# Turning h, q and k by DMA instead of TensorE in a hybrid retention block

### Which function is being tuned?

```python
h = rms_norm(x, g_mixer[i])                       # x: (16, 4096, 1024)
proj = jnp.einsum('bsd,de->bse', h, w_in[i])      # 1024 -> 8192
q, k, v, ret_gate, su, sv, sgu_gate, merge_ret, merge_sgu = jnp.split(proj, split_at, axis=-1)
q = rotary(q.reshape(b, s, RET_HEADS, RET_QK_DIM))
k = rotary(k.reshape(b, s, RET_HEADS, RET_QK_DIM))
ret = retention(q, k, v.reshape(b, s, RET_HEADS, RET_V_DIM))   # chunks of 128, running state
ret = unit_norm(ret, GN_EPS).reshape(b, s, RET_WIDTH) * jax.nn.silu(ret_gate)
sgu = spatial_gating(jax.nn.gelu(su, approximate=False), jax.nn.gelu(sv, approximate=False),
                     sgu_ws[i], sgu_bs[i]) * jax.nn.silu(sgu_gate)
merged = (jax.nn.sigmoid(merge_ret) * jnp.einsum('bse,ed->bsd', ret, w_ret_out[i])
          + jax.nn.sigmoid(merge_sgu) * jnp.einsum('bse,ed->bsd', sgu, w_sgu_out[i]))
x = x + jnp.einsum('bsd,de->bse', merged, w_out[i])
ple_gate = jax.nn.sigmoid(jnp.einsum('bsd,de->bse', rms_norm(x, g_ple[i]), w_ple_gate[i]))
x = x + ple_gate * jnp.einsum('bsp,pd->bsd', p[i], w_ple_proj[i])   # p: (1, 16, 4096, 256)
return rms_norm(x, g_final)
```

### What does the change do?

From the second supertile on, h is turned by a transposing DMA from SBUF to SBUF, issued by ScalarE's queue; eight VectorE instructions (`h_gain`) then multiply hT by the gain in place, in the os/or stage. The rotated q and k are turned in the same way, issued behind the sv evictions, and `qx` computes the scaled q from qkT. p comes already turned from the host, one 512 KB load per supertile. SyncE asks for the next supertile's x rows four weight blocks sooner, ScalarE's squares of them move into the rg stage, and GpSimd's rstd of them stands ahead of those of the retention. The banks are dealt out anew without the groups that are gone.

```diff
@@ TensorE
             def d_tr(s, c):
...
                 transposes(("dt", s, c), hp_x1(s, c), 8)
-                i = 4 * s + c
-                h.wait_ge(p_in[i % 3], 16 * (i // 3 + 1))
-                transposes(("pt", s, c), Pb[:, i % 3], 2)
...
                 for c in range(NCH):
-                    h.wait_ge(*evac("at", s, c))
+                    if s == 0:
+                        h.wait_ge(*evac("at", s, c))
+                    elif c == 0:
+                        h.wait_ge(h_scaled, 8 * s)
...
-                for c in range(NCH):
-                    h.wait_ge(rope_done, 4 * s + c + 1)
-                    transposes(("qt", s, c), hp_rot(s, c), 8)
...
                 for c in range(NCH):
-                    h.wait_ge(*evac("qt", s, c))
+                    h.wait_ge(tr_q[c], 16 * (s + 1))
+                    h.wait_ge(qx_done, 4 * s + c + 1)
...
                     outp_r(s, dt)
-                    if nxt and i in (1, 3, 5):
-                        a_tr(s + 1, i // 2)
-                if nxt:
-                    a_tr(s + 1, 3)
@@ ScalarE
+            def turn_h(s, c):
+                h.wait_ge(a_h, 4 * s + c + 1)
+                if s >= 2 and c == 0:
+                    h.wait_ge(*full("mg", s - 2, 1, 7))
+                h.dma_start_transpose(out=hTv(s)[:, :, chunk(c)], in_=hp_h(s, c)).then_inc(tr_h[c], 16)
+
+            def turn_qk(s, c):
+                h.wait_ge(rope_done, 4 * s + c + 1)
+                if s > 0 and c == 0:
+                    h.wait_ge(*full("rr", s - 1, 3, 1))
+                h.dma_start_transpose(out=qkT[:, :, chunk(c)], in_=hp_rot(s, c)).then_inc(tr_q[c], 16)
...
                         evict(("sv", s, c, hf), Fp[:, c, half(hf)], AF.Gelu)
+                    for n in ((0, 1), (2,), (3,), ())[c]:
+                        turn_qk(s, n)
...
                         evict(("rg", s, c, hf), rg[:, c, half(hf)], AF.Silu)
+                    if nxt:
+                        a_sq(s + 1, c)
...
                 if nxt:
-                    for c in range(NCH):
-                        a_sq(s + 1, c)
-                    for c in range(NCH):
+                    a_cp(s + 1, 0)
+                    for c in range(1, NCH):
                         a_cp(s + 1, c)
+                        turn_h(s + 1, c - 1)
+                    turn_h(s + 1, NCH - 1)
@@ VectorE
-            def qk_tr(s, c):
-                k, _ = U[("qt", s, c)]
-                tp = v3(bank[k][:].bitcast(BF16), 8, 128)
-                h.wait_ge(*full("qt", s, c))
-                h.tensor_copy(out=qkT[:, :, chunk(c)], in_=tp)
-                h.tensor_tensor(out=qxT[:, :, chunk(c)], in0=tp[:, 0:4, :], in1=XIm, op=ALU.mult).then_inc(bank_evac[k], 1)
+            def qx(s, c):
+
+                if c == 0 and s > 0:
+                    h.wait_ge(*full("rr", s - 1, 3, 1))
+                h.wait_ge(tr_q[c], 16 * (s + 1))
+                h.tensor_tensor(out=qxT[:, :, chunk(c)], in0=qkT[:, 0:4, chunk(c)], in1=XIm, op=ALU.mult).then_inc(qx_done, 1)
+
+            def h_gain(s, kt):
+
+                if kt == 0:
+                    for c in range(NCH):
+                        h.wait_ge(tr_h[c], 16 * s)
+                h.tensor_scalar(out=hTv(s)[:, kt, :], in0=hTv(s)[:, kt, :], scalar1=GMIX[:, kt:kt + 1], scalar2=None,
+                                op0=ALU.mult).then_inc(h_scaled, 1)
...
                     or_(s, i + 2, dt)
-                    if nxt and i in (1, 3, 5):
-                        a_tr(s + 1, i // 2)
-                if nxt:
-                    a_tr(s + 1, 3)
+                    if nxt and i in (1, 2, 3, 4):
+                        h_gain(s + 1, 2 * i - 2)
+                        h_gain(s + 1, 2 * i - 1)
@@ GpSimd
+            def load_p(s):
+                if s > 0:
+                    h.wait_ge(*full("ep", s - 1, 3, 1))
+                h.dma_start(out=PT[:], in_=pT_d[s, :, :, :]).then_inc(p_in, 16)
@@ SyncE
             for s in range(nst):
-                release(12)
+                release(8)
                 if s + 1 < nst:
                     for c in range(NCH):
                         load_x(s + 1, c)
-                release(4)
+                release(8)
@@ the host
-    ps = p.reshape(N_CORES, TOK, PLE)
+    ps = np.ascontiguousarray(p.reshape(N_CORES, NST, ST, 2, 128).transpose(0, 1, 4, 3, 2))
```

More of the change, by code:

```diff
@@ L67, in psum_groups @@
             take(("sg", s, dt))
-        for c in range(NCH):
-            take(("qt", s, c))
         for dt in range(8):
@@ L99, in psum_groups @@
             take(("or", s, dt))
[L100 to L103, removed]
         for kind, c in (("d", 0), ("d", 1), ("t", 0), ("d", 2), ("t", 1), ("d", 3), ("t", 2), ("e", 0),
@@ L110, in psum_groups @@
                 take(("dt", s, c))
-                take(("pt", s, c))
             else:
@@ L155, in build_program @@
     x_d = nc.dram_tensor("x", [TOK, D], F32, kind="ExternalInput").ap()
-    p_d = nc.dram_tensor("p", [TOK, PLE], F32, kind="ExternalInput").ap()
+    pT_d = nc.dram_tensor("pT", [NST, 128, 2, ST], F32, kind="ExternalInput").ap()
     wall_d = nc.dram_tensor("wall", [NBLK, 128, 8, 512], F32, kind="ExternalInput").ap()
@@ L205, in build_program @@
         H1T = sb("h1T", [128, 3, 1024], BF16)
-        Pb = sb("pb", [128, 3, 256], BF16)
-        PT = sb("pT", [128, 3, 256], BF16)
+        PT = sb("pT_sb", [128, 2, ST], BF16)
         CS = sb("cs", [128, 2, 768], F32)
@@ L226, in build_program @@
         xr_out = sems("xr_out", 4)
-        p_in = sems("p_in", 3)
+        p_in = sem("p_in")
+        tr_h, tr_q = sems("tr_h", 4), sems("tr_q", 4)
         cs_in = sems("cs_in", 2)
@@ L247, in build_program @@
         merged_done, xo_done = sem("merged_done"), sem("xo_done")
+        h_scaled, qx_done = sem("h_scaled"), sem("qx_done")
         def full(*name):
@@ L427, in e_st @@
                 h1 = v3(H1T[:, i % 3], 8, 128)
-                pt = v3(PT[:, i % 3], 2, 128)
                 h.wait_ge(*evac("dt", s, c))
-                h.wait_ge(*evac("pt", s, c))
+                if c == 0:
+                    h.wait_ge(p_in, 16 * (s + 1))
                 for hf in range(2):
@@ L442, in e_st @@
                     for k2 in range(2):
-                        ins = h.matmul(o, lhsT=pt[:, k2, :], rhs=wpp[:, k2, half(hf)], start=(k2 == 0), stop=(k2 == 1))
+                        ins = h.matmul(o, lhsT=PT[:, k2, chunk(c)], rhs=wpp[:, k2, half(hf)], start=(k2 == 0), stop=(k2 == 1))
                     done(ins, "ep", s, c, hf)
@@ L649, in a_tr @@
                 h.wait_ge(*full("at", s, c))
-                if s >= 2 and c == 0:
-                    h.wait_ge(*full("mg", s - 2, 1, 7))
                 h.tensor_tensor(out=hTv(s)[:, :, chunk(c)], in0=v3(bank[k][:].bitcast(BF16), 8, 128),
@@ L813, in d_tr @@
                                 in1=GPLE.unsqueeze(2).to_broadcast([128, 8, 128]), op=ALU.mult).then_inc(bank_evac[k], 1)
-                k, _ = U[("pt", s, c)]
-                h.wait_ge(*full("pt", s, c))
-                h.tensor_copy(out=v3(PT[:, i % 3], 2, 128), in_=v3(bank[k][:].bitcast(BF16)[:, 0:256], 2, 128)).then_inc(bank_evac[k], 1)
             def est(s, c):
@@ L856, in _ @@
                 for c in range(NCH):
-                    qk_tr(s, c)
+                    qx(s, c)
                 for dt in range(8):
@@ L969, in _ @@
                     h.memset(state_bf[:], 0.0).then_inc(state_zero, 1)
+                if nxt:
+                    for c in range(NCH):
+                        rstd(st_a[:, c], "a", s + 1, c, a_rstd)
                 for c in range(NCH):
@@ L974, in _ @@
                     release(s, 1)
[L975 to L979, removed]
+                load_p(s)
                 release(s, 4)
@@ L982, in _ @@
                     rstd(st_d[:, c], "d", s, c, d_rstd)
-                    if c == 1:
-                        load_p(s, 3)
                 est(s, 0)
@@ L1133 @@
     xs = x.reshape(N_CORES, TOK, D)
-    ps = p.reshape(N_CORES, TOK, PLE)
+    ps = np.ascontiguousarray(p.reshape(N_CORES, NST, ST, 2, 128).transpose(0, 1, 4, 3, 2))
     in_maps = []
     for i in range(N_CORES):
-        in_maps.append({"x": xs[i], "p": ps[i], "wall": wall, "wpp": wpp, "cpack": cpack, "wspack": wspack, "cstab": cstab,
+        in_maps.append({"x": xs[i], "pT": ps[i], "wall": wall, "wpp": wpp, "cpack": cpack, "wspack": wspack, "cstab": cstab,
                         "ident": ident, "bs2": bs2})
```

### What does the profiler show before the change?

The page is one execution under the profiler, slowest core; times in us unless marked ns, Lnnn a source line. Parts: engine busy times, 40 slices in busy tenths (PEclk is TensorE's granted clock), DMA queues, the critical chain, the costliest instruction groups (busy, mean ns, idle before and its releaser), DMA issues.

```text
span 3260.5 us, 50561 instructions; the slowest of 8 cores (3250.2 to 3260.5 us)
## 1 busy us (share of the span) xinstructions
PE 3083.2 (95%) x16384; PEld 1489.9 (46%) x16384; DVE 1810.7 (56%) x3654; ACT 1015.7 (31%) x1584; POOL 577.3 (18%) x868
## 2 busy tenths in 40 slices
PE   3888999999999999999999999999999999999997
PEld 1343444444444444444444444444444444444453
DVE  3155465564647546465564646556475464646645
ACT  1222333323333332332323323332333323323331
POOL 1012022130201202012130211303012130211302
PEclk9989999999999999999999999999999999999999
DMA  7998444544435444444544445444354544445433
GB/s 178 213 226 224 169 149 155 188 170 157 163 141 188 174 166 161 154 165 155 188 168 148 171 142 189 169 156 175 139 180 155 176 168 160 156 152 184 166 117 120
DMA packets 98752, 544.46 MB, mean 167 GB/s; under 512 B 11074, under 2 KB 19266, under 8 KB 46148
## 3 DMA queue, kind: packets, MB, share of 16 engines
q1 hardware_dynamic: 76324, 477.74, 41.2%
q0 software_dynamic: 22176, 63.48, 9.0%
HBM read 512.37 MB, written 58.72 MB: 175 GB/s over the span
## 4 chain that ended last, share of the span: by engine, by line
PE 75%; DVE 9%; issue 6%; DMA 6%; POOL 3%; ACT 1%; DVEq 0%; SPq 0%; POOLq 0%; ACTq 0%
PE bank L343 39%; PE bank L335 15%; PE bank L414 6%; PE bank L437 5%; PE bank L349 3%; DMA ring<-wall 2%; DVE Hp L677 2%; DMA Xr<-x 2%; POOL Xr L934 1%; DVE Fp L673 1%; PE bank L479 1%; PE bank L477 1%; DVE F L824 1%; DVE Fp L674 1%; DMA Fp<-x 1%
## 5 line engine op out<-in xcount | busy, mean ns | idle before, releaser
L335 PE MATMUL bank<-ring,hT 128*128 128x512 bf16 x4096 | 929.0, 388 | 31.5 <-DVE Fp L674 23.7
L343 PE MATMUL bank<-hT,ring 128*128 128x512 bf16 x4096 | 899.8, 380 | 7.8 <-DMA ring<-wall 7.8
L335 PEld LDWEIGHTS bank<-ring,hT 128*128 128x128 bf16 x4096 | 405.2, 100 | 546.2 <-issue 99.2
L343 PEld LDWEIGHTS bank<-hT,ring 128*128 128x128 bf16 x4096 | 398.6, 98 | 479.7 <-issue 12.7
L542 ACT ACTIVATE junk<-Xr 128x1024 bf16<-128x1024 f32 x128 | 134.9, 1054 | 581.7 <-DVE Xr L804 499.3
L973 POOL TENSOR_TENSOR st_rs<-st_rs,mh 128x4 f32<-128x4 f32 x64 | 64.8, 1012 | 1267.9 <-DVE st_rs L747 1267.9
L717 DVE TENSOR_TENSOR Bp<-bank,cpk 128x512 bf16<-128x512 f32 x64 | 42.4, 683 | 432.4 <-PE bank L359 432.4
L343 PE MATMUL bank<-retT,ring 128*128 128x512 bf16 x1024 | 237.5, 380 | 21.9 <-ACT retT L579 21.9
L414 PE MATMUL bank<-ring,mergedT 128*128 128x512 bf16 x1024 | 231.8, 382 | 22.2 <-DVE mergedT L796 16.2
L437 PE MATMUL bank<-ring,h1T 128*128 128x512 bf16 x1024 | 243.3, 381 | 0.0
L343 PE MATMUL bank<-gu,ring 128*128 128x512 bf16 x1024 | 238.4, 381 | 2.4 <-DMA ring<-wall 2.4
(11 more groups left out here) (85 smaller groups left out, 3403.2 us busy)
## 6 DMA issues: line engine op xcount, KB each, us to landing
ring<-wsc SPq DMA_DIRECT2D x360, 1024.0 KB, 6.3
Fp<-x SPq DMA_DIRECT2D x64, 512.0 KB, 11.9
Xr<-x SPq DMA_DIRECT2D x64, 512.0 KB, 9.2
out<-Xr POOLq DMA_DIRECT2D x64, 512.0 KB, 5.0
ring<-wall POOLq DMA_DIRECT2D x24, 1024.0 KB, 19.5
wsc<-ring SPq DMA_DIRECT2D x24, 1024.0 KB, 17.8
cs<-cstab SPq DMA_DIRECT2D x16, 384.0 KB, 9.2
pb<-p POOLq DMA_DIRECT2D x64, 64.0 KB, 3.8
```

The lines of the kernel that those rows point to most:

```text
L335: ins = h.matmul(o, lhsT=hv[:, kt, chunk(c)], rhs=w[:, kt, :], start=(kt == 0), stop=(kt == 7))
L343: ins = h.matmul(o, lhsT=w[:, kt, chunk(m)], rhs=src[:, kt, :], start=(kt == 0), stop=(kt == 7))
```

### How long did it take before?

| | before |
|---|---|
| time, median of 3 runs | 3263.52 us (3260.94 to 3263.58) |
| the profiled execution: its time, span of its slowest core | 3262.07 us, 3260.5 us |
| TensorE matmul busy, instructions | 3083.2 us (95%), 16384 |
| TensorE's granted clock, mean of the slowest core | 0.980 |
| VectorE, ScalarE, GpSimd busy | 56%, 31%, 18% |
| share of TensorE in the chain that ended last | 75% |
| TensorE transposing h, q, k and the retention output (line 349, 2048 instructions), p (128) | 147.5 us busy for the 2048, 220 ns each |
| DMA: moved, mean | 544.46 MB, 167 GB/s |
| four row loads issued by SyncE in a row | 2.13 us |

### What did the forecast say?

TensorE, busy 95% of the span, was taken to bound the kernel; some 63 us of transposes off it, with 18 us coming back through late h, gave 3218 us, range 3195 to 3310 us.

### Did it help?

Run time went up by 1.7%.

The changed kernel takes 3317.27 us in the median of 4 runs (3311.96 to 3319.59), against 3262.23 us before (3260.91 to 3263.58): a ratio of 1.0166, 95% interval 1.0149 to 1.0184. It is slower by 1.7%.

What follows compares the result with a forecast made beforehand.

Steps and rivals of the forecast that it cites:

- TensorE bounds the kernel: Where the change acts, TensorE is busy 95% of the span and waits for others only in short pieces.
- some 63 us of transposes leave it: Transposes of h, q and k, and p leave in-order TensorE: 1.8 x 15 + 1.8 x 16 + 0.45 x 16 us.
- q and k have slack: Rotated q and k are ready early and used only after the v and rg stages; no cost was put on them.
- the last h lands 13 to 15 us after ScalarE's last transpose copy: Each next supertile's h: copy ends at 1414.7, last transfer asked for near 1421, landing near 1428 to 1430.
- VectorE has some 4 us of idle time: Up to the last merged tile, VectorE had some 4 us idle against standing still 3 to 5 us for h.
- 1.2 of the 4.1 us per supertile are lost again: VectorE's wait for late h gives back up to 2 us per supertile; 1.2 us taken, 18 us in all.
- The terms of the landing: For h: ScalarE issues like SyncE's, four in 2.13 us, then plain transfers' landing of 6.3 to 9.2 us.
- a turn lands 6.3 to 9.2 us after its issue: The turned h was priced with the landing time of plain transfers, 6.3 to 9.2 us after issue.
- the early x rows are harmless: The prediction had ScalarE's squares moved ahead and put no cost on the x rows they need.
- The way to a slower kernel: Costly transposing DMA, last h near 1438: merged tiles held some 8 us in 15 supertiles, about 3320 us; slower by over 0.2%: 0.38.

Runs made afterwards that it cites:

- the run with the gains later: Changed kernel with second supertile's h on TensorE, first supertile's x rows late again, and VectorE's h gains moved some 20 us later: 3234.5 us, ratio 0.9919.

### Why was the prediction wrong?

The main cause of the measured outcome: h of the second supertile is turned by DMA while the first supertile's weight traffic fills the DMA engines, and the prediction priced every turn like a plain transfer at the run's median. The four transfers of that h took 9.8 to 59.3 us to land, where those from 500 us on took 3.1 to 18.9 us; VectorE, which works in order, stood 64.8 us in front of its gain, TensorE waited 63.0 us for the merged tiles (the sums of the two branches, which VectorE makes and d reads) behind it, and the first supertile grew from 253 to 317 us. With this one h turned by TensorE again and all else as changed, the kernel took 3254.1 us in place of 3317.3.

Point by point:

- That TensorE bounds the kernel and that some 63 us of transposes leave it: right. Its busy time fell by 57 us, 1120 instructions went, and a supertile after the first takes 193.8 us in the median where it took 196.8. Supertiles at a mean granted clock of 1.00 take 190.6 us where they took 193.8.
- That q and k have slack: right. No wait of an engine for a turned q or k stands among the trace's; they landed in 8.4 us in the median and 27.7 us at most, and are needed a good 60 us after they are asked for.
- That the last h lands 13 to 15 us after ScalarE's last transpose copy, that VectorE has some 4 us of idle time to take up the delay, and that 1.2 of the 4.1 us per supertile are lost again: the idle time was right, the loss came near for another reason. In the quiet supertile shown, h landed 10.7 us after the copy and VectorE waited 0.26 us for it; waits of VectorE up to 3.2 us did not reach TensorE at all. TensorE's wait for the merged tiles grew by 0.9 us, from 0.95 to 1.85 us, because the 16 transposes that had filled this time were gone: it was 1.85 us too in the kernel before where there was no next h to turn, and in the kernel with the residual rows asked for earlier, where no engine waits for a turned h. The prediction put this loss at nothing, so the near agreement is luck. The terms of the landing were mis-sized in opposite ways: an issue took 1.25 us, not the 0.53 us of a row load of SyncE, but in that supertile the landing took 3.2 to 5.1 us, not 6.3 to 9.2.
- That a turn lands 6.3 to 9.2 us after its issue, in each of 15 supertiles: this step failed. The figures are the median landing of the weight loads of the bf16 copy, which exist from the second supertile on (360 of them), and a median over 64 row loads. Neither tells of the first supertile, and neither is a turn. Three of the four turns of the second supertile's h took 43.9 to 59.3 us. The page before showed that the stretch is crowded: the DMA row of its slices begins 7998 and falls to 4 and 5 after, and the first-supertile transfers took 17.8 and 19.5 us. TensorE had gone through it with 23 us of waits for weight blocks in all; an h that VectorE wants within a few us of its issue was new there.
- That the early x rows are harmless was not said but taken for granted. In the first supertile they landed after 33.8 us, and ScalarE's square, now in front of the rg evictions, held TensorE for 24.7 us. With the old place in the first supertile alone the kernel took 3291.5 us, some 26 us less. With h of the second supertile on TensorE, the old place made the first supertile 7 us shorter (254.4 us for 261.7), and the whole kernel's time did not differ measurably.
- The way to a slower kernel was named with its mechanism (a late h, VectorE holding the merged tiles), but as about 8 us in each of 15 supertiles, for about 3320 us. That this sum comes so near the measured time is chance: 63 us fell in one supertile. The upper end of the range, 3310 us, left it out, although the total was stated.
- The rest of the expected gain went in later supertiles. On the slowest core TensorE's waits for merged tiles outside the first supertile came to 57 us in 15 places, up to 15.4 us at once, against 16.2 us in 16 before (15.2 in the same 15). Of the 42 us more, some 13 come from the gone transposes (0.9 us in 14 places), the other 29 from late h. With h of the second supertile on TensorE, the x rows late again in the first, and the residual rows asked for ahead of the v and rg weight blocks, all cores waited 29 us in all, h landed within 5.2 us on the slowest core, and the kernel took 3236.5 us, a ratio of 0.9893 (0.9839 to 0.9948) to before. The 14 later supertiles then sum to 2705.2 us, against 2745.9 us before: 41 us, where the prediction had 45 us for the whole kernel; some 5 us of it go again in the stretch behind the last start (202.5 us in the median, 196.9 before), whose cause is open.

Shown, then: the place of the 63 us, and what removes it; that the x rows add some 22 us beside it; that the residual rows make later h late. Argued only: why the turns take as long as 59 us there. Not run: a kernel that turns h of the second supertile by DMA with less weight traffic beside it, so that the full engines as the reason of those 59 us rest on the DMA rows of that stretch (9.18 MB in 60 us against 14.79 MB before, weight blocks landing after 33 to 37 us) and not on an edit. The turns are themselves part of that crowd: in a later supertile of the kernel with the residual rows ahead, with nothing but weight blocks beside them, two turns of q and k took 18.0 and 28.2 us and a block 21.5 us, where two turns just ahead took 3.2 and 3.4 us (last section). So a turn was slow without the first supertile's traffic too, and so was what passed beside it; no edit tested which of the two slows the other.

### What carries over to other kernels?

When work moves from a busy engine to DMA, look for the stretch where the DMA engines are fullest and give the new transfer its own landing time there; a median over the run hides the start, where weights are loaded. A transfer with a deadline must not be asked for right behind megabytes that have none: moving the latter ahead was enough here from the third supertile's h on; that of the second stayed on TensorE. And where an in-order engine waits for a transfer, count what stands behind it: 65 us on VectorE became 63 us on TensorE, although the merged tiles that TensorE waited for owe nothing to the turned data. Count, too, what the work that you take away had covered: here the removed transposes had filled 0.9 us of a wait in each supertile.

### What did the runs show of the hardware?

The issuing of turns is held up itself where the engines are full: the issue of one turn took 1.25 us in quiet stretches and up to 33.2 us in the first supertile, and ScalarE's next instruction waited behind it (5.08 us in the timeline above).

A turned megabyte costs the DMA engines more than a plain one. In the run with the residual rows ahead, two stretches of the slowest core have only one kind in flight: four turns of h from 1409 to 1417.6 us, and two weight blocks from 1431.5 to 1440 us:

```profile
q10 hardware_dynamic: 4224, 1.05, 65.7%
...
q1 hardware_dynamic: 288, 2.10, 64.2%
```

In 8.6 and 8.5 us the same share of the engines moved half the bytes as turns: packets took 86 us of engine time per MB for the turns and 42 us for the plain transfers. The turns went in packets of 256 bytes, the blocks mostly in packets of 8192, and no run separates the turning from the size of the packets. The Trainium skill, "Advanced Engine Details and Errata", section "X-Bar Transpose (TRN2)", says that transpose DMAs are as fast as regular ones. By the engines' time this case shows otherwise, and the measurement decides; by landing a turn of 0.25 MB was quick when alone (3.1 us).

Side by side, both kinds were slower. From 1490 to 1525 us of the same core, with four turns of q and k among weight blocks (queues, then the landing of the four turns):

```profile
q1 hardware_dynamic: 567, 4.16, 64.0%
q10 hardware_dynamic: 4224, 1.05, 38.8%
...
DMA to landing us min/median/max: 3.2/10.7/28.2
```

That is 207 us of engine time per MB for the turns and 86 us for the plain transfers, 2.4 and 2.1 times what each took alone. From 245 to 305 us of the changed kernel, with the first supertile's traffic, it is 670 us for the turns and 71 us for the plain transfers of q1.

The spread of the cores that stayed came for the most part from TensorE's clock. In the run with the gains later, core 3 ended at 3193.2 us with a mean clock of 0.987 and core 6 at 3233.6 us with 0.975. The mix stage of one supertile, core 3 first, then core 6, then the start of core 6's v stage (us, busy time of the engines, granted clock, DMA share, GB/s):

```profile
1696.50:1701.80 5.30, 5.30 (x42) 2.53 (x41) 4.21 (x8) 0.60 (x1) 0.00 (x0) 1.00 0.70 193
...
1719.40:1725.80 6.40, 6.40 (x42) 2.97 (x42) 5.43 (x10) 0.60 (x1) 0.00 (x0) 0.77 0.63 187
...
1725.80:1728.50 2.70, 2.70 (x9) 1.04 (x8) 2.19 (x4) 0.00 (x0) 0.00 (x0) 0.50 1.01 381
```

Through the small matmuls of this stage core 3 keeps the full clock of 2.4 GHz, while core 6 falls to 0.50, 1.2 GHz, ahead of the v stage. In the median core 3's later supertiles take 191.2 us, at a mean clock of 1.00, and core 6's 194.4 us, at 0.982, so the fall is worth about 3 us in each. The 14 later supertiles sum to 30 of the 40 us between the two cores; the other 10 us were there before, 7.5 of them in the first supertile. Why one core keeps the clock in the same code and another does not was not tried.
